# Projecting an even layer's queries and pool gate beside its attention heads

## The chip, the cores and the metric

The kernel runs on one core of one Trainium2 chip. The metric is device time in microseconds (us). In this text TensorE (PE) is the matmul engine, the vector engine (DVE), ScalarE (ACT) and GpSimd (POOL) are the other engines, and SyncE (SP) issues the loads of the weights. All engines run their own instruction streams in order and meet at semaphores.

## The reference, cut to what matters

Two blocks follow each other on a sequence of 1024 tokens of width 1024, all in float32. The change touches the first layer of the second block only, the "even" layer:

```python
h = rmsnorm(x, g_norm)
proj = h @ w_in
qk, v_a, x_b, q_m, z = jnp.split(proj, cuts, axis=-1)
a_out = dilated_attention_mixer(qk, v_a, cos, sin)     # 4 heads, 3 dilated groups each
b_out = multiscale_pool(x_b, w_pool, pool_scale)       # means over 2, 4, 8, 16 tokens, then a mix
m_out = memory_attention(q_m, mem_n, w_mem_kv)         # 4 heads over 256 memory rows
y = jnp.concatenate([a_out, b_out, m_out], axis=-1) * jax.nn.silu(z)
return x + y @ w_out
```

Each of the three parts of y is 512 wide. z has a part of 512 for each: one for the attention heads ("head z", one tile of 128 columns a head), one for the pool ("pool z"), one for the memory attention ("even memory z"). q_m is called "even q".

## The kernel before, in words

**Dense matmuls.** Every projection is cut into tiles of 128 output columns. A tile is computed in two halves of 512 tokens, half b in PSUM bank b, by `dense_half` (line 343 is its matmul). Weights and activations are split into a high and a low part, so that each of the eight k-steps of a half is three matmuls: 24 matmuls a half tile, 12 for an output projection with four k-steps. SyncE loads the weights of a tile into one of two slots, GpSimd splits them (lines 2671 and 2676). Only banks 0 and 1 serve dense work, so a half tile can start when the half before it in the same bank has been taken out (semaphores `dense_free`). `project` evicts with ScalarE (line 398), `add_out` adds to the running sum with the vector engine (line 491), `gate_z` takes Silu on ScalarE (line 424), multiplies and splits into y_hi and y_lo on the vector engine (lines 435 to 439). `project_away` evicts with ScalarE into a staging tile and stores it to the DRAM tensor `away`; `room` waits until the store before it has landed.

**The plan.** The program is a list of sections. In each section there are three threads of stages, "dense", "aux" and "side". A stage has a planned length in us and a generator for each engine that takes part; the generator yields fractions of that length. `play` merges the threads of a section, engine by engine, by these planned times: they set only the order of the instructions in each engine's stream, not when they run. A stage also waits for the other engines to have ended the stages before it in its thread. The planned length of a dense stage is 1.3 us for each k-step, times a pace; a pace over 1 thins the dense matmuls out among the other work.

**The even layer.** Four heads h follow each other, one section a head. The dense thread holds head z of h, and head v and the six tiles of queries and keys of h + 1 (`project_head`, at `HEAD_PACE`). The side thread holds the join of head h - 1 and `rope`, the rotary step of head h + 1 on the vector engine, one pass of four instructions (lines 2095 to 2098) for each of the six tiles. The aux thread holds three groups of dilated attention (`attention`: scores line 889; bias and maximum lines 942 and 945 on the vector engine; exponentials line 917 on ScalarE; the sums' copy line 961; transposes line 902; the copy of those on ScalarE line 927; values line 2159), and then the start of `dilated_join`: maxima are spread to all tokens by 48 matmuls, copied, compared, the sums are spread by 48 more (line 2185 for both), and weighted sums are taken (line 2227). The rest of the join (line 2236 to 2251: reciprocals, products, the split into y_hi and y_lo) runs at the start of the next head's section. Heads 0 and 2 use tiles of `acc`, heads 1 and 3 tiles of `wrk` (`wt(j)`); tiles 9 and 10 of `wrk` hold the rotary tables; `acc` 7 holds the head's values by token.

Head 3 has no next head. Its dense thread holds head z and the four tiles of pool x at pace 1. After the last join come two sections. The first has even q (into `acc` 4 to 7), the pool's weights, the pool's sums on the vector engine (`p_dve`, lines 2325 to 2330), and the reading back of x from DRAM in two halves of 2 MB. The second has output A (the heads' part of the output projection, eight tiles of four k-steps), the pool's mix (line 2359, and line 2366 on ScalarE) and pool z with its gate. Then comes output B (the pool's part) beside the memory attention (its values are transposed by line 1772), whose keys and values are fetched from `away` first.

In an ordinary section the lines that keep the order are of this form:

```python
stage("pool weights", 5.0, act=p_load)
stage("pool sums", 26.0, dve=p_dve)
```

Of the kernel before, what the change touches and what calls it, by code (L numbers as in the profile page):

```python
# [52 lines left out]
HEAD_PACE = 1.3  # L53
# [109 lines left out]
def _hybrid(nc, ctx, A, out):  # L163
# [315 lines left out]
    def add_out(name, r, y_ready, sum_there=None, old=None, new=None):  # L479
# [3 lines left out]
        def f_dve(dve):  # L483
            if sum_there:
                sum_there(dve)
# [628 lines left out]
    away = nc.dram_tensor("away", [48, P, T], F32, kind="Internal").ap()  # L1114
# [14 lines left out]
    def project_away(name, r, bias, func=None, pace=AHEAD_PACE):  # L1129

        at = next_away[0]
# [5 lines left out]
        def f_act(act):  # L1137
            for j in range(r.n):
                for b in range(2):
# [4 lines left out]
                    ins = nc.scalar.activation(wt(10, b), ps[:, b, :], f if bias or f != ACT.Identity else ACT.Copy,  # L1144
# [3 lines left out]
                    send(act, away[at + j, :, b * HALF:(b + 1) * HALF], wt(10, b), b)  # L1148
# [787 lines left out]
    x_is_back = sig.take("x_is_back", 1)  # L1936
# [182 lines left out]
    v_tok = acc[:, 7, :]  # L2119

    def dilated_group(h, g):
        q_t, k_t, v_t = head_tile(h, g), head_tile(h, 3 + g), head_tile(h, 6)
# [11 lines left out]
        def vt_act(act):  # L2134
            nc.scalar.activation(v_tok, ps[:, 2:4, :].rearrange("p a w -> p (a w)"), ACT.Copy)
# [127 lines left out]
    rope(0, r_qk, 55.4)  # L2263
    for h in range(4):
# [12 lines left out]
        if h < 3:  # L2277
# [4 lines left out]
            rope(h + 1, r_qk, 11.8 if h else 20.8, HEAD_PACE)  # L2282
        else:
# [4 lines left out]
            project("pool x", r_px, acc_at, before=lambda act, j, b: head_free(act, 4))  # L2288
# [19 lines left out]
    def x_upper(act):  # L2308
        act.wait_ge(join_done.sem, join_done.nth(3))
        load(act, wrk[:, 4:8, :], x_fm.rearrange("k p t -> p k t")[:, 4:8, :])  # L2310
    on("side")
    stage("last head joined", 22.0)
    stage("upper half of x back", 0.5, act=x_upper)
    on("aux")

    def p_dve(dve):
        ch = chains["dve"]
        for i in range(4):
# [3 lines left out]
            x, src, s = acc[:, i, :], acc[:, i, :], 1  # L2322
# [8 lines left out]
    stage("pool weights", 5.0, act=p_load)  # L2331
# [13 lines left out]
    def first_sum(j, b):  # L2345
        return acc_at(j, b) if j < 4 else wt(j, b)
# [386 lines left out]
```

## Time and profile before

| | us |
|---|---|
| median of 3 runs | 3864.75 (3854.51 to 3866.74) |
| span of the profiled execution | 3856.7 |
| TensorE matmul busy in it | 3463.8 (90%) |
| vector engine busy | 1803.7 (47%) |
| GpSimd busy | 1581.2 (41%) |
| ScalarE busy | 908.5 (24%) |
| mean granted TensorE clock | 0.951 of full speed |

The page shows no time of the profiled execution other than its span, from first to last instruction. Times in rows are us from the span's start. In a timeline a row is: start, length, engine, line, operation, output<-input, shape, count, and in brackets the idle time of the engine just before it with what ended it; neighbouring instructions of one kind are merged into one row. A row of the windows view is: the stretch, its length, busy time (and instructions) of PE, of its weight loads, of DVE, of ACT and of POOL, then the granted TensorE clock as a share of full speed (0.50 is 1.2 GHz, 1.00 is 2.4 GHz), the mean busy share of the 16 DMA engines, and the GB/s that they moved. DVEq, ACTq and PEq are the engines' sequencers.

### The profile page before, as it was taken

The numbers are of one execution on the slowest core, as the hardware profiler recorded it, in microseconds if no ns is written. First come the engines' busy times: TensorE is split into PE (matmuls) and PEld (weight loads), VectorE is DVE, ScalarE is ACT, GpSimd is POOL, SyncE is SP. The second block draws the span as 40 slices with busy tenths as digits, with TensorE's granted clock in tenths as the row PEclk, the third lists the DMA queues.
The fourth block names the chain that finished last, engine by engine and source line by source line (L and its number), as shares of the span: only waits on it lengthen the run. The fifth ranks groups of instructions, "written<-read, shape, count | busy, mean of one in ns | idle before, by whom it ended". The sixth has DMA issues, their size and how long they took to land.

```text
span 3856.7 us, 43293 instructions
## 1 busy us (share of the span) xinstructions
PE 3463.8 (90%) x16228; PEld 2777.9 (72%) x16228; DVE 1803.7 (47%) x2368; ACT 908.5 (24%) x1689; POOL 1581.2 (41%) x2013
## 2 busy tenths in 40 slices
PE   7998899978978999979899898889868989999988
PEld 6777888867865667757677577777756767678867
DVE  5763323236794454653523546474543344222333
ACT  3232212122002342323112322222221122210021
POOL 3544832204692224533354254243313434334523
PEclk9999999979999999989999999899979999999999
DMA  3122321102222012121112110000002101111211
GB/s 112 50 71 66 104 66 55 55 6 77 53 84 76 20 31 66 39 93 41 46 47 88 69 44 28 23 28 28 28 12 79 55 23 48 46 54 37 82 36 66
DMA packets 300658, 205.30 MB, mean 53 GB/s; under 512 B 25749, under 2 KB 277657, under 8 KB 300473
## 3 DMA queue, kind: packets, MB, share of 16 engines
q1 hardware_dynamic: 271241, 132.77, 12.5%
q10 hardware_dynamic: 29232, 69.95, 5.0%
q8 instruction: 129, 2.11, 0.2%
q14 instruction: 56, 0.46, 0.0%
HBM read 173.06 MB, written 29.63 MB: 53 GB/s over the span
## 4 chain that ended last, share of the span: by engine, by line
PE 61%; DVE 15%; ACT 4%; POOL 4%; issue 2%; PEld 1%; ACTq 1%; DMA 1%; PEldq 1%; DVEq 0%; POOLq 0%; SPq 0%
PE ps L343 45%; PE ps L1417 4%; PE ps L889 3%; DVE wrk L753 3%; POOL w_lo L2676 2%; ACT wrk L917 2%; PE ps L902 1%; POOL w_hi L2671 1%; PE ps L1788 1%; DVE wrk L942 1%; PE ps L2159 1%; DVE small L945 1%; PE ps L779 1%; DVE wrk L732 1%; PEld ps L2185 1%
## 5 line engine op out<-in xcount | busy, mean ns | idle before, releaser
L2671 POOL TENSOR_TENSOR w_hi<-w_raw,pool_one 128x256 fp32r<-128x256 f32 x1004 | 688.9, 715 | 2223.1 <-PE ps L343 2190.8
L343 PE MATMUL ps<-h_hi,w_hi 128*128 128x512 f32 x2928 | 1207.1, 412 | 83.2 <-POOL w_lo L2676 23.8
L343 PE MATMUL ps<-h_lo,w_hi 128*128 128x512 f32 x2928 | 1154.3, 394 | 0.0
L343 PE MATMUL ps<-h_hi,w_lo 128*128 128x512 f32 x2928 | 1154.0, 394 | 0.0
L2676 POOL TENSOR_TENSOR w_lo<-w_raw,w_hi 128x256 fp32r<-128x256 f32 x1004 | 893.4, 918 | 23.2
L343 PEld LDWEIGHTS ps<-h_hi,w_hi 128*128 128x128 f32 x2928 | 558.4, 191 | 258.7 <-issue 100.8
L343 PEld LDWEIGHTS ps<-h_hi,w_lo 128*128 128x128 f32 x2928 | 557.5, 190 | 121.4
L343 PEld LDWEIGHTS ps<-h_lo,w_hi 128*128 128x128 f32 x2928 | 559.9, 191 | 113.7 <-issue 9.4
L343 PE MATMUL ps<-y_hi,w_hi 128*128 128x512 f32 x704 | 290.8, 413 | 30.9 <-issue 30.1
L343 PE MATMUL ps<-y_hi,w_lo 128*128 128x512 f32 x704 | 277.5, 394 | 0.0
L343 PE MATMUL ps<-y_lo,w_hi 128*128 128x512 f32 x704 | 277.3, 394 | 0.0
L753 DVE SCALAR_TENSOR_TENSOR wrk<-wrk,cols 128x1023 f32<-128x1023 f32 (+29 forms) x144 | 211.9, 1537 | 0.9 <-DVE acc L469 0.2
L343 PEld LDWEIGHTS ps<-y_hi,w_hi 128*128 128x128 f32 x704 | 134.1, 190 | 75.4 <-issue 49.3
L1417 PE MATMUL ps<-wrk 128*128 128x128 f32 x1216 | 171.7, 293 | 16.6 <-DVE wrk L1517 7.7
L1417 PEld LDWEIGHTS ps<-wrk 128*128 128x128 f32 x1216 | 159.6, 205 | 34.3 <-DVE wrk L1517 17.0
L343 PEld LDWEIGHTS ps<-y_lo,w_hi 128*128 128x128 f32 x704 | 134.3, 191 | 29.7 <-issue 3.6
L343 PEld LDWEIGHTS ps<-y_hi,w_lo 128*128 128x128 f32 x704 | 133.9, 190 | 28.9
L473 DVE TENSOR_TENSOR wrk<-ps,wrk 128x512 f32<-128x512 f32 x64 | 44.1, 689 | 225.2 <-PE ps L343 224.5
L457 ACT ACTIVATE wrk<-ps,cols 128x512 f32<-128x512 f32 x80 | 55.1, 689 | 374.9 <-PE ps L343 332.9
L889 PE MATMUL ps<-wrk 128*128 128x128 f32 (+3 forms) x416 | 97.9, 389 | 45.9 <-ACT wrk L917 33.3
L889 PEld LDWEIGHTS ps<-wrk 128*128 128x128 f32 (+1 forms) x416 | 79.2, 232 | 64.8 <-ACT wrk L917 39.1
L927 ACT ACTIVATE wrk<-ps 128x1024 f32<-128x1024 f32 (+1 forms) x64 | 61.4, 959 | 258.2 <-PE ps L902 258.2
(358 smaller groups left out, 3798.6 us busy)
## 6 DMA issues: line engine op xcount, KB each, us to landing
w_raw<-in_w_in SPq DMA_DIRECT2D x87, 512.0 KB
w_raw<-in_even_w_in SPq DMA_DIRECT2D x48, 512.0 KB
away<-wrk ACTq DMA_DIRECT2D x80, 256.0 KB, 2.0
wrk<-away ACTq DMA_DIRECT2D x32, 512.0 KB
w_raw<-in_odd_w_in SPq DMA_DIRECT2D x32, 512.0 KB
wrk<-in_x ACTq DMA_DIRECT2D x16, 512.0 KB, 8.1
w_raw<-in_w_br SPq DMA_DIRECT2D x32, 256.0 KB
w_raw<-in_even_w_out SPq DMA_DIRECT2D x24, 256.0 KB
```

Source lines behind the costliest of these rows:

```text
L343: mm = nc.tensor.matmul(ps[:, b, 0:n], w[:, slot, k, :], rhs(part, k, b), start=(k == 0 and q == 0), stop=(k == nk - 1 and q == 2))
L457: nc.scalar.activation(wt(gt, b), ps[:, b, :], ACT.Sigmoid, bias=gate_bias(i)).then_inc(dense_free[b], 1)
L473: nc.vector.tensor_tensor(wt(gt, b), ps[:, b, :], wt(gt, b), ALU.mult).then_inc(dense_free[b], 1)
L732: ch.link(nc.vector.reciprocal(wt(rs, i % 2), wt(rs, i % 2)))
L753: ins = nc.vector.scalar_tensor_tensor(dsts[i][:, s:T], tiles[i][:, 0:T - s], w, dsts[i][:, s:T], ALU.mult, ALU.add)
L779: mm = nc.tensor.matmul(ps[:, 4 + b, :], ones, tile(k, b), start=(k == 0), stop=(k == nk - 1))
L889: mm = nc.tensor.matmul(S[:, u, c], l, r, start=True, stop=True)
L917: ins = nc.scalar.activation(SB[:, u, lo:256], src, ACT.Exp, bias=nmx[:, u:u + 1], scale=1.0 if has_bias else scale, accum_out=den[:, u:u ...
L927: nc.scalar.activation(PB[:, 0:nkb], PT[:, 0:nkb], ACT.Copy).then_inc(pt_ready.sem, 1)
L1417: mm = nc.tensor.matmul(four(dst)[:, h, :], lhsT(h), rhs(h), start=True, stop=True)
L2671: ins = nc.gpsimd.tensor_tensor(hi, raw, one[:, 0:2], ALU.mult)
L2676: ins = nc.gpsimd.tensor_tensor(lo, raw, hi.bitcast(F32), ALU.subtract)
```

## The change

- In the sections of heads 0 to 2 the dense thread gets two more tiles each, behind the queries and keys of the next head: even q's first two tiles, its last two, and pool z's first two (with Silu). They are evicted into a free part of y_hi (`y_spare_hi[:, 3]`) and stored to `away`, which grows to 64 tiles. `HEAD_PACE` goes from 1.3 to 1.1.
- In head 3 pool x goes to `acc` 4 to 7 at pace 1.4; behind it the lower half of x is loaded into `acc` 0 to 3, and the last two tiles of pool z are projected and stored, at pace 1.4. The head's values by token go to `y_spare_hi[:, 3]`, since `acc` 7 is taken.
- The section of even q falls away. Output A follows the last join. ScalarE issues the upper half of x ahead of the pool's weights. The pool's sums run beside output A; behind them ScalarE fetches even q into `acc` 4 to 7 and pool z's tiles into `wrk` 8, 10, 9 and 8 again (the third after the pool's mix, the fourth after the first tile's gate).
- The pool's gate is one multiplication for a tile on the vector engine; the split into y_hi and y_lo goes half tile by half tile on ScalarE and the vector engine once output A has read the old parts.

```diff
-HEAD_PACE = 1.3
+HEAD_PACE = 1.1
...
             for j in range(r.n):
                 for b in range(2):
                     yield when(r, j, b)
+                    if sum_there and b == 0:
+                        sum_there(dve, j)
...
+            on("dense")
+            first, func = ((C2_Q, None), (C2_Q + 2 * P, None), (C2_Z + W, lambda j: ACT.Silu))[h]
+            at_early.append(project_away("ahead", run(1, *both(w2, first)), None, func, HEAD_PACE,
+                                         lambda b: y_spare_hi[:, 3, b * HALF:(b + 1) * HALF]))
...
-            project("pool x", r_px, acc_at, before=lambda act, j, b: head_free(act, 4))
+            project("pool x", r_px, lambda j, b: acc_at(4 + j, b), before=lambda act, j, b: head_free(act, 4), pace=1.4)
+            def x_lower(act):
+                act.dma_start(acc[:, 0:4, :], x_fm.rearrange("k p t -> p k t")[:, 0:4, :]).then_inc(x_lower_in, 16)
+            stage("lower half of x back", 0.5, act=x_lower)
+            at_early.append(project_away("pool z ahead", run(1, *both(w2, C2_Z + W + 2 * P)), None,
+                                         lambda j: ACT.Silu, 1.4))
+            stage("stored", 1.0, act=stored_away)
...
-    project("even q", run(2, *both(w2, C2_Q)), lambda j, b: acc_at(4 + j, b), before=lambda act, j, b: head_free(act, 4))
+    r_oa = run(4, *both(w2o[0], 0), 4, 4)
+    add_out("even out A", r_oa, lambda pe, k, b: pe.wait_ge(join_done.sem, join_done.nth(3)),
+            x_there, first_sum, first_sum)
+    pool_z = (8, 10, 9, 8)
+    def pool_z_load(act, j):
+        act.dma_start(wt(pool_z[j]), away[at_early[2 + j // 2] + j % 2]).then_inc(pool_z_in[j], 16)
+    def parts_act(act):
+        for i in range(8):
+            yield i / 9
+            act.wait_ge(pgated.sem, pgated.nth(i % 4))
+            out_ready(act, r_oa.t0 + 7, 1)
+            nc.scalar.activation(half_y(y_hi, i), wt(i % 4, i // 4), ACT.Copy).then_inc(prounded.sem, 1)
+    def parts_dve(dve):
+        for i in range(8):
+            yield (i + 0.9) / 9
+            dve.wait_ge(prounded.sem, prounded.nth(i))
+            nc.vector.tensor_tensor(half_y(y_lo, i), wt(i % 4, i // 4), half_y(y_hi, i).bitcast(F32),
+                                    ALU.subtract).then_inc(p_done.sem, 1)
+    stage("pool in parts", 8.0, ("act", "dve"), act=parts_act, dve=parts_dve)
...
     def p_load(act):
+        act.wait_ge(join_done.sem, join_done.nth(3))
+        act.dma_start(wrk[:, 4:8, :], x_fm.rearrange("k p t -> p k t")[:, 4:8, :]).then_inc(x_upper_in, 16)
         load(act, wt(9)[:, 0:HALF].rearrange("p (g d) -> p g d", g=4),
              A["even_w_pool_2"][0].rearrange("g c d -> c g d"))
...
-    stage("pool weights", 5.0, act=p_load)
-    stage("pool sums", 26.0, dve=p_dve)
+    stage("pool weights, upper half of x back", 5.0, act=p_load)
+    stage("pool sums", 22.0, dve=p_dve)
+    def q_back(act):
+        for j in range(4):
+            act.dma_start(acc[:, 4 + j, :], away[at_early[j // 2] + j % 2]).then_inc(even_q_in, 16)
+        pool_z_load(act, 0)
+        pool_z_load(act, 1)
+    stage("even q and pool z back", 0.5, act=q_back)
...
+        pool_z_load(act, 2)
+        yield 0.95
+        act.wait_ge(pgated.sem, pgated.nth(0))
+        pool_z_load(act, 3)
+    def pg_dve(dve):
+        for j in range(4):
+            yield (2 * j + 3) / 10 if j < 3 else 0.99
+            dve.wait_ge(ptaken.sem, ptaken.nth(2 * j + 1))
+            dve.wait_ge(pool_z_in[j], 16)
+            nc.vector.tensor_tensor(wt(j), wt(j), wt(pool_z[j]), ALU.mult).then_inc(pgated.sem, 1)
-    stage("pool mix", 20.0, pe=p_pe, act=p_act)
-    p_done = gate_z("pool z", run(2, *both(w2, C2_Z + W)), wt, None, 10,
-           o_ready=lambda j, b: (ptaken.sem, ptaken.nth(2 * j + b)))
+    stage("pool mix", 14.0, pe=p_pe, act=p_act, dve=pg_dve)
...
-    add_out("even out B", run(4, *both(w2o[1], 0), 4, 4), gated_in(p_done), None, first_sum, first_sum)
+    add_out("even out B", run(4, *both(w2o[1], 0), 4, 4), halves_in(p_done), None, first_sum, first_sum)
```

## Rows read from the trace of the kernel before

**Rows 1.** The page: the span, and the chain that ended last by line.

```profile
span 3856.7 us, 43293 instructions
...
PE ps L343 45%; PE ps L1417 4%; PE ps L889 3%; DVE wrk L753 3%; POOL w_lo L2676 2%; ACT wrk L917 2%; PE ps L902 1%; POOL w_hi L2671 1%; PE ps L1788 1%; DVE wrk L942 1%; PE ps L2159 1%; DVE small L945 1%; PE ps L779 1%; DVE wrk L732 1%; PEld ps L2185 1%
```

**Rows 2.** Windows by stage: head 1, then head 3.

```profile
2400.80:2561.70 160.90, 139.04 (x704) 117.58 (x704) 95.47 (x109) 41.49 (x82) 62.90 (x66) 0.93 0.09 27
...
2722.10:2872.40 150.30, 111.60 (x561) 96.47 (x560) 56.45 (x78) 35.82 (x76) 27.99 (x42) 0.83 0.07 21
```

**Rows 3.** Timeline of TensorE in head 1: the instructions with idle before them.

```profile
2433.97 3.79 PE L889 MATMUL ps<-wrk 128*128 128x128 f32 x16 [8.74 <-ACT wrk L917]
...
2473.22 4.13 PE L889 MATMUL ps<-wrk 128*128 128x128 f32 x16 [2.64 <-ACT wrk L917]
...
2494.28 1.97 PE L902 MATMUL ps<-cst,wrk 128*128 128x128 f32 x8 [3.64 <-DVE small L961]
...
2515.72 1.16 PE L889 MATMUL ps<-wrk 128*128 128x128 f32 x8 [1.15 <-ACT wrk L917]
...
2528.88 0.66 PE L902 MATMUL ps<-cst,wrk 128*128 128x128 f32 x4 [1.05 <-DVE small L961]
...
2554.56 7.15 PE L2185 MATMUL ps<-cst,small 128*128 128x128 f32 x48 [2.95 <-DVEq L2614]
```

**Rows 4.** Timeline of the vector engine: the last join and the pool's sums.

```profile
2872.49 3.44 DVE L2227 TENSOR_TENSOR wrk<-ps,wrk 128x1024 f32<-128x1024 f32 x3 [7.29 <-PEq L2614]
...
2898.02 1.23 DVE L2251 TENSOR_TENSOR y_lo<-wrk,y_hi 128x1024 fp32r<-128x1024 f32 x1
2902.38 0.15 DVE L2325 COPY wrk<-acc 128x1 f32<-128x1 f32 x1 [3.13 <-ACTq L2614]
...
2923.54 0.59 DVE L2330 TENSOR_TENSOR wrk<-small,acc 128x16 f32<-128x16 f32 x1
```

**Rows 5.** Timeline of TensorE: even q's second tile, output B's start, the memory attention's start.

```profile
2903.18 0.76 PE L343 MATMUL ps<-h_hi,w_hi 128*128 128x512 f32 x1 [19.34 <-ACT acc L398]
...
3033.31 0.47 PE L343 MATMUL ps<-y_hi,w_hi 128*128 128x512 f32 x1 [0.26 <-issue]
...
3040.24 1.04 PE L1772 MATMUL ps<-cst,wrk 128*128 128x128 f32 x8
```

**Rows 6.** Timeline of ScalarE and its queue after the last join.

```profile
2902.43 1.09 ACT L398 ACTIVATE acc<-ps 128x512 f32<-128x512 f32 x2 [34.17 <-DMA wrk<-in_even_w_pool]
...
2915.76 0.60 ACT L398 ACTIVATE acc<-ps 128x512 f32<-128x512 f32 x1 [4.84 <-PE ps L343]
2915.86 0.38 ACTq L980 DMA_DIRECT2D wrk<-x_fm  x1
```

**Rows 7.** Timeline of TensorE in output A: the first and third mix.

```profile
2939.16 1.02 PE L2359 MATMUL ps<-wrk 128*128 128x512 f32 x2
...
2945.03 1.02 PE L2359 MATMUL ps<-wrk 128*128 128x512 f32 x2
```

**Rows 8.** Timeline of the vector engine: ends of two rotary passes, plain and by residue.

```profile
2482.70 0.01 DVE L2095 LOAD_MASK_SELECT y_spare<-acc  x1 [9.34 <-ACT acc L2073]
...
2487.16 1.64 DVE L2098 TENSOR_TENSOR acc<-acc,y_spare 32x1024 f32<-32x1024 f32 x1
...
2554.60 1.32 DVE L2095 STREAM_SHUFFLE y_spare<-acc 32x1024 f32<-32x1024 f32 x1
...
2560.23 1.64 DVE L2098 TENSOR_TENSOR acc<-acc,y_spare 32x1024 f32<-32x1024 f32 x1
```

**Rows 9.** Timeline of ScalarE at head 3's first exponentials.

```profile
2749.32 0.60 ACT L398 ACTIVATE acc<-ps 128x512 f32<-128x512 f32 x1 [11.86 <-DVEq L2252]
2749.94 1.28 ACT L917 ACT_TABLE_LOAD   x1
```

**Rows 10.** Windows while a 2 MB half of x is loaded.

```profile
2920.00:2922.00 2.00, 2.00 (x10) 1.66 (x9) 1.93 (x4) 0.60 (x1) 2.00 (x2) 1.00 1.03 424
2922.00:2924.00 2.00, 2.00 (x11) 1.65 (x10) 1.93 (x3) 0.00 (x0) 1.92 (x2) 1.00 0.47 193
```

More of the change, by code:

```diff
@@ L1127, in room, with project_away @@
             act.wait_ge(away_done[b], 16 * naway[b])
-    def project_away(name, r, bias, func=None, pace=AHEAD_PACE):
+    def project_away(name, r, bias, func=None, pace=AHEAD_PACE, staging=None):
+        staging = staging or (lambda b: wt(10, b))
         at = next_away[0]
@@ L2134, in vt_act @@
         def vt_act(act):
+            if (h, g) == (3, 0):
+                room(act, 0)
+                room(act, 1)
             nc.scalar.activation(v_tok, ps[:, 2:4, :].rearrange("p a w -> p (a w)"), ACT.Copy)
@@ L2306, in p_load @@
         loads_done(act)
[L2308 to L2314, printed above, removed]
     def p_dve(dve):
@@ L2330, in p_dve @@
             ch.link(nc.vector.tensor_tensor(wt(i)[:, 0:16], small[:, 64:80], x[:, 0:16], ALU.subtract))
-    stage("pool weights", 5.0, act=p_load)
-    stage("pool sums", 26.0, dve=p_dve)
-    def x_restore(act):
-        load(act, acc[:, 0:4, :], x_fm.rearrange("k p t -> p k t")[:, 0:4, :])
-        yield 0.95
-        loads_done(act)
-        act.drain().then_inc(x_is_back.sem, 1)
-    stage("x back", 10.0, act=x_restore)
-    section()
-    on("dense")
-    def first_sum(j, b):
-        return acc_at(j, b) if j < 4 else wt(j, b)
-    add_out("even out A", run(4, *both(w2o[0], 0), 4, 4),
-            lambda pe, k, b: pe.wait_ge(join_done.sem, join_done.nth(3)),
-            lambda dve: dve.wait_ge(x_is_back.sem, x_is_back.nth(0)), first_sum, first_sum)
-    on("aux")
-    pooled = sig.take("pool_out", 8)
-    ptaken = sig.take("pool_taken", 8)
+    stage("pool weights, upper half of x back", 5.0, act=p_load)
[6 more added lines that the diff above has]
+    stage("even q and pool z back", 0.5, act=q_back)
     def p_pe(pe):
@@ L2367, in p_act, with even_q_there, pool_parted @@
                                  scale=col("even_pool_scale_2", i // 2)).then_inc(ptaken.sem, 1)
-    stage("pool mix", 20.0, pe=p_pe, act=p_act)
-    on("dense")
-    p_done = gate_z("pool z", run(2, *both(w2, C2_Z + W)), wt, None, 10,
-           o_ready=lambda j, b: (ptaken.sem, ptaken.nth(2 * j + b)))
+        pool_z_load(act, 2)
[9 more added lines that the diff above has]
+    stage("pool mix", 14.0, pe=p_pe, act=p_act, dve=pg_dve)
     section()
     on("dense")
-    add_out("even out B", run(4, *both(w2o[1], 0), 4, 4), gated_in(p_done), None, first_sum, first_sum)
+    add_out("even out B", run(4, *both(w2o[1], 0), 4, 4), halves_in(p_done), None, first_sum, first_sum)
     on("aux")
     fetch("even k v", [(8, at_kv[1]), (9, at_kv[1] + 1)], 6.0)
+    def even_q_there(pe):
+        pe.wait_ge(even_q_in, 64)
+    def pool_parted(eng):
+        eng.wait_ge(p_done.sem, p_done.nth(7))
+    stage("even q there", 0.1, pe=even_q_there, act=pool_parted, dve=pool_parted)
     memory_attention("even", lambda h: acc[:, 4 + h, :], 8, 9, 0, 1, us=75.0)
```

27 lines of the change are left out of this document (19 added, 8 removed).

## The prediction

> **What bounds the kernel now.** I read the page first: the largest entry of the chain that ended last is TensorE's line 343, the dense matmuls [rows 1]. So a change pays where TensorE idles or runs slowly, and the next view is the windows by stage: four stretches of attention heads 0 to 3, the last join, output A, pool z, output B. In head 1 TensorE is busy 139.0 of 160.9 us at a granted clock of 0.93; in head 3, 111.6 of 150.3 at 0.83 [rows 2]. Head 2 repeats head 1. The timeline of head 1 names the idle: 8.74, 2.64, 3.64, 1.15, 1.05 and 2.95 us, 20.2 together [rows 3]. The clock's 7% of 160.9 is 11 us, of which I put 8 on work behind the gaps (the last spread, 7.15 us, is such work) and the rest in the gaps. Idle and slow work together are 28 us a head.
>
> Next the timeline of the vector engine at the last join: it works from 2872.49 to 2899.25, and the pool's sums begin 3.13 us later [rows 4]. TensorE does one tile of even q there and then stands 19.34 us [rows 5], because ScalarE's queue holds the wait for the join and the pool's weights ahead of even q's evictions [rows 6]. From the join's end (call it J, 2899.3) to output B's first matmul at 3033.31 [rows 5] 134.0 us pass: the rest of even q, output A with the pool's mix, pool z.
>
> **Units.** A dense half tile is 24 matmuls in 4.84 + 0.60 = 5.44 us from eviction to eviction [rows 6], 0.227 each. The plan interleaves by two k-steps, 6 matmuls, which I call a chunk: 1.36 us. A tile is 8 chunks, 10.9 us. A half tile of an output projection, 12 matmuls, is 2.72 us.
>
> **Part 1: six tiles move into heads 0 to 2, two into head 3.** That is 16 chunks, 21.8 us, per head, four evictions of 0.6 us, and four stores issued by ScalarE, which is busy 41 of 161 us there. The loads and splits of the weights move with the tiles: GpSimd is busy 63 us for eight tiles, so two more make it 79 of 160 [rows 2]. To see where the chunks land I counted due times in the plan. At pace 1.1 a chunk of queries and keys is due each 1.43 us instead of 1.69. Against before, seven single chunks are added between attention steps, three more while the maxima are joined, three between the last spreads and three behind them, ahead of the next head's z.
>
> The gaps then stand as follows.
> - 8.74: TensorE waits for the previous head's join, a chain on the vector engine like that of rows 4. The three leftover chunks (4.1) go into it, and the last rotary pass no longer stands ahead of that chain (about 1): 3.7 left.
> - 2.64 takes one chunk: 1.3 left. But two chunks ahead of it, and a rotary pass now due before group 0's last copy, delay that step by 3 to 4 us.
> - 3.64 came from a rotary pass that had waited 9.34 us for its tile [rows 8]. At the new pace the tile is there a step earlier; the gap closes and some 5 us come back, slow work included.
> - 1.15 fills. In group 2 two rotary passes now stand ahead of the vector engine's copy of the sums (line 961), which releases TensorE's transposes. A pass is four instructions, 6.1 us plain or 7.3 by residue [rows 8]; the chunks beside them cover all but 2.0 and 4.7 us, against 1.05 before.
> - 2.95 closes and the spreads regain full clock, but the three chunks between them hold the weighted sums back by 4.1.
>
> Walked through step by step, the period from last spread to last spread goes from 160.9 to about 169: **+8 us for each of heads 1 and 2, +10 for head 0**, which has no join gap to fill; 26 together. Bounds per head: 0 (all 21.8 fit into the 28) and 21.8 (nothing fits). Head 3: pool x is stretched to pace 1.4, so chunks leave the first half, where they held the chain, and stand beside steps of the second half that had none. Some 10 us gained up to group 1 are mostly given back where the chunks are longer than group 2's gaps: **-3**, bounds -11 and +10.
>
> One charge of that walk is ScalarE's table. Pool z is evicted with Silu between exponentials, so two loads stand ahead of head 3's second exponential of group 2. A load's row is 1.28 us and begins 0.02 us after the eviction before it ends [rows 9]; two make 2.6, and they are in the -3. The Trainium skill (ScalarE: Activation LUTs, "What ACT_TABLE_LOAD costs") puts a switch at about 2.66 us, a drain of some 1.38 included; by that rule the sum would be 2.7 us worse. The row shows no drain of that size ahead of the load, so I keep the row.
>
> **Part 2: from J to output B.** With even q gone TensorE stands through the whole join; that costs nothing by itself, since output A needs the join. After J:
> - ScalarE issues the upper half of x (2 MB) before the pool's weights, in one queue. Before, the sums followed the join by 3.13 us [rows 4]. A 2 MB load issued at 2915.86 [rows 6] kept the queue moving data until about 2923 [rows 10], 7 us. No row shows whether the second transfer waits for the first; bounds 3.1 and 9.3. I take 9.3, as the 2 MB load alone held the DMA engines at 1.03 of their time [rows 10].
> - The pool's sums (21.7 us, [rows 4]) wait for those weights on the vector engine, and 15 of output A's 16 additions are behind them in its order. With two PSUM banks TensorE stalls after a few halves. Blocks of 3.0, 4.5, 5.7 and 8.5 us alternate with two or three additions of 0.69: the sums end at J+38.4, tile 4 at J+40.
> - Tiles 5 to 7 (six halves, 16.3 us) and eight mixes end at J+63.6. A mix adds 0.9 us: two mixes and three chunks (4.08) took 5.87 [rows 7].
> - Even q (2 MB) is fetched ahead of pool z in the same queue from J+38.5 on. At 3.5 us a MB the first z tiles land at J+49 to 51, just ahead of the additions queued behind their gates. The third is loaded after the last mix, at J+60.4, and lands at J+63.5; gates of 1.23 us and the last additions end at J+67.5.
> - The roundings run on ScalarE beside this; the differences (0.69) feed output B's k-steps (0.68). With 1.3 us for a cold clock, which the wait of 19.34 also brought, output B starts at **J+70**; before, J+134.0.
> - The memory attention's first transposes came 6.9 us behind output B's start [rows 5]. Its fetch is now issued behind eight roundings: 8.3, so 1.4 more.
>
> Saved: 134.0 - 70 - 1.4 = **62.6 us**. Bounds: 69 (weights land at once) and 56 (every load a third slower). From there on nothing changes.
>
> **Sum.** 26 - 3 - 62.6 = -39.6. Against the profiled execution's span of 3856.7 [rows 1] that is 3817. The page gives no other time of that execution; the median of the runs shown, 3864.75, lies 8.0 above its span, and I carry the difference over: **3825 us**. About 0.3% (11.6 us) is what a measurement of this kernel tells from no change.
>
> **The rivals.**
> - *The heads swallow their tiles whole.* 28 us are free and 21.8 come in; against it, the gaps are not where the chunks fall, and two new ones arise. -62.6 - 3 = -65.6: 3799. Chance 0.20.
> - *Heads 0 to 2 swallow nothing:* 139 of 161 busy looks like an engine that is the bound. +65.4 - 65.6 = 0: 3865. Against it, the 8.74 and 2.95 gaps take seven chunks or more. Chance 0.10.
> - *Slower: the chunks sit on the attention chain of all four heads.* Place: between scores, exponentials and transposes, whose order on TensorE is fixed, so that the idle moves along with the chain. Price 64 x 1.36 = 87, against 62.6: +24, 3889. It decides from 46 of the 64 chunks on; my walk leaves 23 us, some 17. Chance 0.05.
> - *A wait takes the place of the removed one:* refetched tiles come late, and the vector engine, in order, holds output A's additions behind a gate. At twice the time per MB the two loads cost 15 more: 3840. Chance 0.05.
> - The likeliest, heads at 4 to 14 us each: 0.60, own range 3809 to 3843.
>
> **How the numbers follow.** Faster: 0.60, 0.20, 0.05 and 0.02 of the second rival's spread, 0.87. Same: 0.06 of the second. Slower: 0.05 and its last 0.02, 0.07. The range 3796 to 3850 holds the likeliest, the first and the fourth, and leaves out most of the other two.
>
> **What would show it.** Right: last spread to last spread of heads 1 and 2 about 169 us, with gaps of about 2 and 5 us ahead of group 2's transposes, released by line 961; the pool's sums 9 us after the join; output B's first matmul 70 us after it; the third pool z tile the last to land. Wrong: heads of 160 or 180 us, sums 3 us after the join, or output B not before J+80.

## The result, and the profile after

The changed kernel takes 3852.68 us (median of 14 runs, 3844.83 to 3864.67) against 3864.72 for the kernel before beside it (14 runs): ratio 0.9975, 95% interval 0.9963 to 0.9986, some 10 us (5 to 14) where 40 were forecast. The forecast range, 3796 to 3850, does not hold the time. The sign was right; three quarters of the gain are missing.

The page of the changed kernel, its span and the chain that ended last (against [rows 1]):

```profile
span 3843.1 us, 43289 instructions
...
PE ps L343 45%; PE ps L1418 3%; PE ps L889 3%; DVE wrk L753 3%; POOL w_lo L2724 2%; POOL w_hi L2719 1%; PE ps L902 1%; PEld ps L343 1%; ACT wrk L917 1%; PE ps L1789 1%; PEld ps L2187 1%; PE ps L2161 1%; PEldq L2662 1%; PE ps L779 1%; DVE wrk L732 1%
```

The chain still names line 343 at 45%, so the page tells nothing of where the gain went. Of the 13.6 us between the two spans, 7.0 arise ahead of head 0, in work that the change does not touch: values turned at 2259.11 instead of 2266.12, most of it between 600 and 900 us, where the granted clock was 0.95 here and 0.92 in the profile of before. In the eighteen profiled runs below this mark lies between 2259 and 2275, without regard to the change. So stages are compared, each from its own start (line numbers have moved: spreads are now line 2187, values 2161, transposes of v 2130, the split of the weights 2719 and 2724).

| us | before | after | difference | forecast |
|---|---|---|---|---|
| head 0, values turned to last spread | 134.6 | 153.1 | +18.5 | +10 |
| head 1, last spread to last spread | 161.0 | 177.5 | +16.6 | +8 |
| head 2 | 160.4 | 177.4 | +17.0 | +8 |
| head 3 | 150.3 | 152.4 | +2.1 | -3 |
| join's end to output B (after: from output A's first matmul, 0.2 us behind the join) | 134.0 | 73.8 | -60.2 | -64.0 |
| output B to memory attention's transposes | 6.9 | 8.8 | +1.8 | +1.4 |

The section after the join did nearly what was forecast; the heads took 54 us, not 23. Together the stages of the table give -4, and the last join -1.4, at the low end of the 5 to 14 us of the medians. Windows of head 1, head 3 and of the join's end to output B in the changed kernel; the first two answer to [rows 2]:

```profile
2412.20:2589.70 177.50, 159.57 (x801) 133.69 (x800) 97.12 (x107) 43.34 (x86) 74.04 (x80) 0.95 0.12 36
...
2767.20:2919.50 152.30, 130.09 (x674) 110.26 (x674) 60.84 (x77) 42.76 (x84) 46.29 (x56) 0.93 0.14 45
...
2945.10:3018.90 73.80, 57.72 (x208) 42.66 (x209) 40.81 (x54) 9.21 (x15) 29.89 (x32) 0.92 0.32 114
```

In head 1 TensorE is busy 20.5 us longer, as it must be with two tiles more, but its idle time has fallen only from 21.9 to 17.9. The timeline of TensorE in head 1 names that idle, against [rows 3] (the last row shown is the last spread, which ends the period):

```profile
2446.57 3.78 PE L889 MATMUL ps<-wrk 128*128 128x128 f32 x16 [5.38 <-ACT wrk L917]
...
2475.48 1.20 PE L2130 MATMUL ps<-cst,wrk 128*128 128x128 f32 x8 [1.55 <-issue]
...
2491.14 2.25 PE L889 MATMUL ps<-wrk 128*128 128x128 f32 x8 [2.18 <-ACT wrk L917]
...
2529.03 1.16 PE L889 MATMUL ps<-wrk 128*128 128x128 f32 x8 [0.71 <-ACT wrk L917]
...
2532.51 0.66 PE L902 MATMUL ps<-cst,wrk 128*128 128x128 f32 x4 [0.93 <-DVE small L961]
...
2549.22 1.11 PE L902 MATMUL ps<-cst,wrk 128*128 128x128 f32 x4 [5.57 <-DVE small L961]
...
2552.69 1.87 PE L2161 MATMUL ps<-wrk,acc 128*128 128x128 f32 x8
...
2587.77 1.95 PE L2187 MATMUL ps<-cst,small 128*128 128x128 f32 x16
```

The gaps of 3.64 and 2.95 us are gone and the 8.74 has shrunk to 5.38. The gap of 5.57 ahead of group 2's second transposes is new at this size, and work behind it is slow: the values of line 2161 take 1.87 us where 1.05 is their length in the same group's first half. The vector engine just ahead of that gap:

```profile
2540.81 0.01 DVE L2095 LOAD_MASK_SELECT y_spare<-acc  x1 [2.92 <-ACT acc L2073]
...
2542.21 2.35 DVE L2096 TENSOR_TENSOR acc<-acc,wrk 32x1024 f32<-32x1024 f32 x1
...
2546.91 1.64 DVE L2098 TENSOR_TENSOR acc<-acc,y_spare 32x1024 f32<-32x1024 f32 x1
2548.58 0.58 DVE L961 COPY small<-small 128x4 f32<-128x4 f32 x1
```

ScalarE's last exponential for that copy had ended at 2542.10:

```profile
2541.91 0.19 ACT L917 ACTIVATION_READ_ACCUMULATOR wrk<-wrk,small 128x1 f32 x1
```

So the copy came 6.5 us late, behind a rotary pass that had itself waited 2.92 us for its tile.

After the last join, the vector engine (against [rows 4]): end of the join, first and last row of the pool's sums, first and third gate of pool z:

```profile
2943.70 1.23 DVE L2253 TENSOR_TENSOR y_lo<-wrk,y_hi 128x1024 fp32r<-128x1024 f32 x1
...
2953.89 0.15 DVE L2370 COPY wrk<-acc 128x1 f32<-128x1 f32 x1 [2.55 <-ACTq L2662]
...
2986.47 0.58 DVE L2375 TENSOR_TENSOR wrk<-small,acc 128x16 f32<-128x16 f32 x1
...
2998.05 1.45 DVE L2410 TENSOR_TENSOR wrk<-wrk 128x1024 f32<-128x1024 f32 x1 [0.27 <-DMA wrk<-away]
...
3013.60 1.23 DVE L2410 TENSOR_TENSOR wrk<-wrk 128x1024 f32<-128x1024 f32 x1 [6.86 <-DMA wrk<-away]
```

and TensorE's first matmul of output A, of output B, and the memory attention's transposes (against [rows 5]):

```profile
2945.10 0.77 PE L343 MATMUL ps<-y_hi,w_hi 128*128 128x512 f32 x1 [25.56 <-DVEq L2254]
...
3018.92 0.77 PE L343 MATMUL ps<-y_hi,w_hi 128*128 128x512 f32 x1 [5.33 <-DVE y_lo L2348]
...
3027.68 1.06 PE L1773 MATMUL ps<-cst,wrk 128*128 128x128 f32 x8 [0.23 <-issue]
```

The sums follow the join by 9.0 us, and the third pool z tile is the last that a gate waits for (6.86 us), much as the sign-posts said.

### The profile page after: what moved, and what is told of

Its sections match the earlier page's. It is cut to its first block, busy times and chain, and to the rows that moved or that the text cites. A ratio compares the mean times of both kernels' runs of the same rounds, so it can differ in the third digit from the quotient of the medians.

```text
span 3843.1 us, 43289 instructions
## 1 busy us (share of the span) xinstructions
PE 3454.5 (90%) x16228; PEld 2764.2 (72%) x16228; DVE 1810.1 (47%) x2356; ACT 917.0 (24%) x1701; POOL 1588.2 (41%) x2013
## 3 DMA queue, kind: packets, MB, share of 16 engines
q1 hardware_dynamic: 271241, 132.77, 12.5%
## 4 chain that ended last, share of the span: by engine, by line
PE 60%; DVE 15%; POOL 4%; ACT 4%; issue 2%; PEld 2%; DMA 1%; ACTq 1%; PEldq 1%; DVEq 0%; POOLq 0%; SPq 0%
PE ps L343 45%; PE ps L1418 3%; PE ps L889 3%; DVE wrk L753 3%; POOL w_lo L2724 2%; POOL w_hi L2719 1%; PE ps L902 1%; PEld ps L343 1%; ACT wrk L917 1%; PE ps L1789 1%; PEld ps L2187 1%; PE ps L2161 1%; PEldq L2662 1%; PE ps L779 1%; DVE wrk L732 1%
## 5 line engine op out<-in xcount | busy, mean ns | idle before, releaser
L1418 PE MATMUL ps<-wrk 128*128 128x128 f32 x1216 | 165.4, 286 | 16.4 <-DVE wrk L1518 7.7
L1418 PEld LDWEIGHTS ps<-wrk 128*128 128x128 f32 x1216 | 153.6, 198 | 34.0 <-DVE wrk L1518 16.9
L889 PEld LDWEIGHTS ps<-wrk 128*128 128x128 f32 (+1 forms) x416 | 77.8, 227 | 58.0 <-ACT wrk L917 33.2
```

The costliest lines, as they stand in the source:

```text
L889: mm = nc.tensor.matmul(S[:, u, c], l, r, start=True, stop=True)
L1418: mm = nc.tensor.matmul(four(dst)[:, h, :], lhsT(h), rhs(h), start=True, stop=True)
```

## The experiments

Open was what the heads pay for. Three theories stood against each other: A, the rotary passes stand in the wrong place on the vector engine; B, TensorE is full and the tiles cost their own length; C, GpSimd's splits slow the join. All stages are in this table, by the same marks as above (J: first matmul of output A; the runs named "before" have the old section behind the heads). A ratio is to the kernel before on the same chip, with its 95% interval; a bare time is one run. Stages repeat closely where the code is the same: heads 0 and 1 take 152.9 to 153.1 and 177.4 to 177.5 us in after, e5 and e6. So stages of single runs are compared, and single times are not.

| run | heads 0, 1, 2, 3 | sum | J to output B | time |
|---|---|---|---|---|
| before | 134.6, 161.0, 160.4, 150.3 | 606.3 | | 3864.7 |
| after | 153.1, 177.5, 177.4, 152.4 | 660.4 | 73.8 | 0.9975 (0.9963 to 0.9986) |
| e3 before, pace 1.1 | 149.1, 170.8, 170.6, 150.5 | 641.0 | | 3888.9 |
| e16 before, 1.1, passes placed | 137.3, 160.2, 158.7, 150.2 | 606.4 | | 3866.8 |
| e10 before, pace 1.2 | 135.9, 158.9, 158.6, 150.2 | 603.6 | | 3862.5 |
| e1 passes 2.5 later | 148.3, 173.4, 172.4, 152.5 | 646.5 | 69.6 | 0.9943 (0.9926 to 0.996) |
| e13 passes placed | 141.5, 165.7, 165.4, 150.6 | 623.2 | 73.4 | 0.9883 (0.9857 to 0.9908) |
| e9 as e1, tiles at 1.5 | 148.5, 170.2, 168.8, 149.2 | 636.7 | 73.5 | 3833.4 |
| e15 as e13, tiles at 1.5 | 141.9, 162.1, 163.0, 149.8 | 616.8 | 69.4 | 3813.8 |
| e2 pace 1.3 | 140.9, 170.9, 170.7, 160.4 | 642.9 | 74.3 | 3840.4 |
| e8 pace 1.2, passes placed | 138.2, 162.0, 162.4, 153.0 | 615.7 | 69.6 | 0.9854 (0.9834 to 0.9874) |
| e4 pair in the join | 152.9, 177.4, 173.1, 149.9 | 653.2 | 75.0 | 0.9976 (0.9965 to 0.9986) |
| e5 pool weights early | 152.9, 177.4, 177.5, 155.7 | 663.4 | 68.4 | 3858.4 |
| e6 pool z in own tiles | 152.9, 177.4, 177.6, 152.3 | 660.1 | 70.6 | 3846.0 |
| e7 e1, e4, e5, e6 together | 148.2, 173.5, 170.4, 154.3 | 646.4 | 67.1 | 0.99 (0.9874 to 0.9926) |
| e11 e8 with e5, e6 | 138.2, 162.0, 162.5, 159.8 | 622.5 | 68.0 | 0.9852 (0.9825 to 0.9879) |
| e12 same at pace 1.15 | 138.4, 160.2, 159.1, 152.4 | 610.0 | 65.7 | 0.9828 (0.9804 to 0.9851) |
| e14 e12, later wait | 138.1, 160.1, 160.2, 151.1 | 609.5 | 65.6 | 0.9831 (0.9803 to 0.9859) |

**The pace without the tiles.** Kernel before:

```diff
-HEAD_PACE = 1.3
+HEAD_PACE = 1.1
```

> The kernel before with HEAD_PACE 1.1 instead of 1.3, without any of the moved tiles. Theory A: two rotary passes come ahead of the sums' copy in group 2 here too, with fewer chunks to cover them; last spread to last spread of heads 1 and 2 rises from 160.9 to some 165. Theory B: the pace by itself is worth nothing, 160 to 161, and all of the 17 us is the tiles' own. Theory C: the join's vector instructions are slow only where splits fall beside them.

The four heads rose by 34.7 us and the kernel to 3888.9, without one matmul added. B is out: the pace alone makes 34.7 of the changed kernel's 54.1, and the tiles add 19.4, where their own length is 87. A had the sign, at less than half the size (165 expected in a head, 170.8 measured). TensorE in head 1 of this run, at group 2's second transposes, the second spread of maxima and the first of the sums:

```profile
2545.49 1.11 PE L902 MATMUL ps<-cst,wrk 128*128 128x128 f32 x4 [5.56 <-DVE small L961]
...
2558.53 3.83 PE L2185 MATMUL ps<-cst,small 128*128 128x128 f32 x32
...
2574.05 1.19 PE L2185 MATMUL ps<-cst,small 128*128 128x128 f32 x4 [11.69 <-DVEq L2614]
```

The 5.56 us gap is the changed kernel's. The 11.69 is what pace 1.1 leaves where the maxima are joined; in the changed kernel the tiles fill it.

**The passes alone, without and with the tiles.** The dense work stays at 1.1; the order of TensorE, ScalarE and GpSimd is unchanged to the instruction, only the vector engine's passes move:

```diff
-            rope(h + 1, r_qk, 11.8 if h else 20.8, HEAD_PACE)
+            rope(h + 1, r_qk, 14.8 if h else 23.8, 1.15)
```

> The kernel before, without the moved tiles, at pace 1.1 with the same places of the passes. With the passes due at pace 1.1 it took 170.8 for a head, at 1.3 160.9. If the passes' places are what pace 1.1 cost: 158 to 161. If the closer chunks cost by themselves: 164 or more.

606.4 against 641.0, and against 606.3 before: in sum, all that pace 1.1 cost were the passes' places. TensorE in head 1 of this run at the same two steps:

```profile
2537.97 0.60 PE L902 MATMUL ps<-cst,wrk 128*128 128x128 f32 x4
...
2563.45 8.54 PE L2185 MATMUL ps<-cst,small 128*128 128x128 f32 x48 [10.99 <-DVEq L2614]
```

and the vector engine, where the copy now comes ahead of the fifth pass:

```profile
2536.61 0.70 DVE L961 COPY small<-small 128x4 f32<-128x4 f32 x1 [3.81 <-ACT wrk L917]
...
2542.13 0.01 DVE L2095 LOAD_MASK_SELECT y_spare<-acc  x1 [0.21 <-issue]
```

> The changed kernel, dense work at pace 1.1 as it was made, with the rotary passes alone at the due times of the run at pace 1.15: each one stands behind the copy that TensorE or the next group waits for, the third also behind the sorting of the values by residue, the sixth behind the joint maximum. If the passes' places are the whole difference: heads 1 and 2 at 160 to 163, the four heads at 615 or less against the changed kernel's 660. If the number of chunks ahead of each step counts as well: about 166, the 3.1 and 1.4 us gaps of the first experiment closed and their half clock, and 625 to 635.

With the tiles the same edit takes the heads from 660.4 to 623.2, 37.2 us, and the kernel to 3815.17 (ratio 0.9883), 45 us (35 to 55) below before, where 40 were forecast for the change as made. What is left of 177.5 in head 1 is 165.7, where the second of the two expectations stood. The rest over e16, 16.9 us in four heads, is the tiles' own.

A smaller shift, tried first, shows that each place counts:

```diff
-            rope(h + 1, r_qk, 11.8 if h else 20.8, HEAD_PACE)
+            rope(h + 1, r_qk, 14.3 if h else 23.3, HEAD_PACE)
```

> The changed kernel with the rotary passes of heads 0 to 2 due 2.5 us later in the plan, nothing else. On the vector engine four of the six passes of a head then stand one place later: the first and third behind the copy of the second values, the fourth and fifth behind the copy of the sums (line 961) in group 2. Theory A (passes in the wrong place): the gaps of 1.55, 0.93 and 5.57 us in a head close, and the half clock behind the last one goes too; last spread to last spread of heads 1 and 2 falls from 177.5 to about 169, all three heads together by some 25 us. Theory B (TensorE is full): 16 chunks of 1.36 us have to go in and the idle only moves to other places; 176 or more. Theory C (GpSimd's splits beside the join cost the difference): the join's vector instructions stay at 1.5 to 1.65 us instead of 1.23, and the period falls by no more than 3.

173.4, not 169: the 5.57 gap closed, but the third pass now stood ahead of the sorting of the values by residue (line 2124) and left 3.1 us of idle ahead of group 2 (its scores start 6.0 us later than in e13), and the fifth ahead of the copy of the second values (line 2171, taken at 2555.02, right behind that pass) left 1.4 ahead of the spread of the maxima.

**Where the chunks stand.** The moved tiles at pace 1.5, so that more of them is left for the join's gap, with either place of the passes:

```diff
-            at_early.append(project_away("ahead", run(1, *both(w2, first)), None, func, HEAD_PACE,
+            at_early.append(project_away("ahead", run(1, *both(w2, first)), None, func, 1.5,
```

> The changed kernel with the late passes of the first experiment, queries and keys still at pace 1.1, but the two moved tiles at pace 1.5, so that some seven of their chunks instead of three are left for the gap in which TensorE waits for the join. Theory (a chunk is free in that gap and costs 1.36 us ahead of a step that did not wait): heads 1 and 2 fall from 173.4 to 168 or 169 with the first scores' gap closed from 5.4 to near 0. Rival (what pace 1.2 gave came from the queries and keys, not from the tiles' place): 172 or more.

In the next text "the first kernel of this call" is e13.

> Passes as in the first kernel of this call, and the moved tiles at pace 1.5, so that seven of their chunks and not three lie in the join's gap. If a chunk in that gap is free and one ahead of a step is not: 3 to 4 us a head less than the first kernel of this call. If the passes are all: no less.

3.2 and 3.6 us less in heads 1 and 2 with the poor places (173.4 and 172.4 to 170.2 and 168.8), 3.6 and 2.5 with the good ones; e9's 168 or 169 came in head 2 alone. The times do not tell e15 (3813.84, one run) from e13 (3810.54 to 3819.72). The scores that wait for the join, which these texts call the first scores, are those of group 0's second half. Their wait in head 1, in the run of e13 and then in that of e15:

```profile
2446.26 3.68 PE L889 MATMUL ps<-wrk 128*128 128x128 f32 x16 [5.36 <-ACT wrk L917]
```

```profile
2451.60 2.05 PE L889 MATMUL ps<-wrk 128*128 128x128 f32 x16 [1.28 <-ACT wrk L917]
```

Three chunks (4.1 us) went into that gap, and the scores start at 34.33 us after the last spread in both: they cost nothing there. The scores' own 3.68 us, slow behind the gap, are 2.05 without it.

**Other paces.** The changed kernel with `HEAD_PACE` 1.3, and with 1.2 and each pass behind its copy:

```diff
-HEAD_PACE = 1.1
+HEAD_PACE = 1.2
...
-            rope(h + 1, r_qk, 11.8 if h else 20.8, HEAD_PACE)
+            rope(h + 1, r_qk, 12.3 if h else 21.3, HEAD_PACE)
```

> The changed kernel with HEAD_PACE back at 1.3: the tiles stay in the heads, the rotary passes go back to the places that they had before the change, and more of the dense chunks are left for the end of a head. Theory A: the 5.57 us gap goes, the gap of 3.64 before the second transposes of group 1 comes back, last spread to last spread about 172. Theory B: 177, as many chunks go in. Theory C: the splits fall elsewhere, so the join's instructions can be back at 1.23 us with some 3 us less.

> The changed kernel with HEAD_PACE 1.2 and the rotary passes due 0.5 us later, so that none of them stands ahead of a copy of the sums in group 2. Pace 1.1 took 177.5 for a head, with late passes 173.4; pace 1.3 took 170.9, and handed 10 us to head 3. Theory A, revised (a dense chunk costs where it is put ahead of a step of the attention that was not waiting, and nothing in a gap): heads 1 and 2 at 167 to 170, head 3 at 152 to 156, the four heads together 638 or less against 660 and 646.5 with late passes. Theory B (the tiles cost what they cost): between the two paces, 171 to 173 a head, no better in sum than 643.

At 1.3 heads 1 and 2 take 170.9 and 170.7, near theory A's 172, and the gap ahead of group 1's second transposes is back (3.65). Twelve chunks are left behind the last spread, more than the join's gap holds, and head 3 pays 8 us over the changed kernel. At 1.2 eight are left, the first scores come 3.8 us later than in before and everything behind catches up: 162.0. The expectation of 167 was too high.

> The kernel before, without the moved tiles, at HEAD_PACE 1.2 with the rotary passes due 0.5 us later. It measures what the tiles cost at this pace: with them heads 1 and 2 took 162.0 and 162.4. If the heads really swallow the tiles, 158 to 162 here; if the good part of pace 1.2 lies in the queries and keys alone, 150 or less.

The same two numbers in the kernel before give 603.6, and 158.9 and 158.6 in heads 1 and 2, as expected of heads that swallow the tiles. The eight tiles, 87 us of chunks, thus cost 12.1 us in e8: the heads swallow 75 of the 87. e12, at pace 1.15, lies only 6.4 over e10, but it differs from e10 in its pace, passes and loads too.

**Two tiles in the last join.** Head 2's pair goes to the dense thread of head 3, behind a stage of 11 us without work:

```diff
+            stage("last weights taken", 11.0)
+            at_early.append(project_away("pool z in the join", run(1, *both(w2, C2_Z + W)), None,
+                                         lambda j: ACT.Silu, 1.0))
+            at_early[2:] = at_early[3], at_early[2]
```

> The changed kernel with head 2's two tiles of pool z projected during the last join, where TensorE stands idle for 25.6 us, instead of in head 2. Theory A and B both: head 2 without the tiles takes some 165 instead of 177.5, and the two tiles (21.8 us) lie beside the join. Where they part is the join: if nothing is slowed, last spread to output A's first matmul stays at 25.6 us and the kernel gains 12 to 14 us; theory C has the join's vector instructions go from 1.23 us towards 1.65 where GpSimd splits the two tiles' weights, +2 to +4 us there. A rival to all: output A's own weights are split late, and its first matmul comes 5 us or more after the join.

TensorE at the last join of this run, the pair's first matmul and output A's:

```profile
2926.17 0.47 PE L343 MATMUL ps<-h_hi,w_hi 128*128 128x512 f32 x1 [0.23 <-issue]
...
2952.26 0.47 PE L343 MATMUL ps<-y_hi,w_hi 128*128 128x512 f32 x1 [4.07 <-DVEq L2254]
```

The pair hides there: the join takes 26.3 us instead of 25.6. But head 2 gave back only 4.3 us, not 12.5. The expected number had charged the pair with what the passes cost: e3's head 2, with these passes and no tile, takes 170.6, and this one 173.1. The four heads are 7 us shorter, of which the ratio shows nothing (its interval is 4 us either way, and J to output B is 1.2 longer).

**The loads after the join.** The pool's weights loaded behind pool x, in head 3; and pool z fetched ahead of even q, into `wrk` 8 and 10 and `acc` 4 and 5 (the first two tiles of even q follow the fourth rounding):

```diff
             stage("lower half of x back", 0.5, act=x_lower)
+            stage("pool weights", 0.5, act=pool_weights)
...
+        return (wt(8), wt(10), acc[:, 4, :], acc[:, 5, :])[j]
...
+            if i == 3:
+                q_load(act, 0)
+                q_load(act, 1)
```

> The changed kernel with the pool's weights loaded in head 3 instead of behind the upper half of x. Theory: the sums waited 8.8 us after the join only because they stand behind that small load in ScalarE's queue; now they begin within 1 us of the join, and output B follows the join by 66 to 68 us instead of 73.8. Rival: the section is bound by what comes behind (halves of output A in two PSUM banks, tiles of pool z on their way), and output B stays at 72 or more.

The vector engine's first row of the sums in this run (join's end 2961.70):

```profile
2962.78 0.15 DVE L2373 COPY wrk<-acc 128x1 f32<-128x1 f32 x1 [1.08 <-ACTq L2665]
```

The sums start 1.1 us after the join, and output B follows by 68.4, 5.4 less than in the changed kernel. Head 3 gave 3.3 of it back. ScalarE's rows say why: the weights now stand behind the lower half of x, 2 MB, in the same queue, and ScalarE waits for them in the middle of group 2:

```profile
2884.45 0.39 ACTq L980 DMA_DIRECT2D wrk<-in_even_w_pool  x1
...
2892.91 0.60 ACT L927 ACTIVATE wrk<-ps 128x512 f32<-128x512 f32 x1 [6.37 <-DMA wrk<-in_even_w_pool]
```

> The changed kernel with all four tiles of pool z fetched ahead of even q, the third and fourth into tiles of acc that the sums have freed; the first two tiles of even q follow behind the fourth rounding. Theory: the third gate no longer waits 6.9 us for a tile that could only be loaded after the last mix; output B follows the join by 68 to 69 us instead of 73.8. Rival: the mixes and output A's own halves end at join + 64.5 to 68 anyway, and the gain is 2 us or less; or even q, now last in the queue, holds the memory attention's first scores back and takes the gain again.

The third and fourth gates wait for no tile any more:

```profile
3011.26 1.23 DVE L2414 TENSOR_TENSOR wrk<-wrk,acc 128x1024 f32<-128x1024 f32 x1
...
3016.19 1.22 DVE L2414 TENSOR_TENSOR wrk<-wrk,acc 128x1024 f32<-128x1024 f32 x1
```

70.6, two thirds of the expected gain. All four edits together, with the passes of e1:

> The changed kernel with the rotary passes due 2.5 us later, head 2's two tiles of pool z in the last join, the pool's weights loaded in head 3 and pool z in tiles of its own. If the four gains add up by stages: heads 0 to 3 some 18 us shorter, last join +1, join to output B 10 to 12 shorter, together 27 to 30 us below the changed kernel, about 3824. If the section after the join is bound by one thing, its two edits give 6 together and the whole 21 to 24, about 3830.

67.1 behind J, but the heads were those of e1 and the pair's 7 us did not come on top; 3829.07, the second of the two expectations.

**The best version.** Both loads with pace 1.2, with 1.15 and the passes of e13, and with ScalarE's wait for the weights moved to the end of head 3 (`stage("pool weights there", 0.1, act=loads_done)` behind `stored`):

> Pace 1.2 with late passes, and both edits of the section after the join: the pool's weights loaded in head 3, pool z in tiles of its own. By stages: heads as with pace 1.2 alone (138, 162, 162, 153), join to the memory attention's first transposes 75 instead of 79 us; 3803 to 3804. If head 3 pays for the early load, as a single look at that edit suggested (155.7 against 152.4), 3807 and no gain.

> The same as the run with pace 1.2 and both loads, at pace 1.15, with the passes in the same places of the vector engine's order. Six chunks instead of eight are left for the join's gap of 6.4 chunks, and two more stand ahead of the attention's steps. Theory: the same within 2 us a head; if the chunks ahead of steps are what costs, 2 to 3 us a head more, some 3812.

> The run at pace 1.15 with both loads, ScalarE waiting for the pool's weights at the end of head 3 instead of right behind their issue, where they stand behind 2 MB of x in the queue. If that wait held head 3: 2 to 3 us less there, 150, and 3792. If it was hidden: no difference.

At pace 1.2 ScalarE waits 7.37 us for the weights, TensorE stands 3.59 us behind that wait, and head 3 takes 159.8, so the loads gained nothing. At 1.15 it is 152.4, and with the later wait 151.1; the times, 3794.76 and 3797.5 (ratios 0.9828 and 0.9831), do not tell e12 and e14 apart. Both are 63 to 66 us below before (by the medians and by the ratios) and some 55 below the change as made. Windows of head 1 and of J to output B in e14:

```profile
2407.90:2568.10 160.20, 154.58 (x801) 129.73 (x800) 93.17 (x107) 43.80 (x86) 64.16 (x81) 0.99 0.13 40
...
2904.90:2970.50 65.60, 55.64 (x209) 41.39 (x209) 39.62 (x54) 7.49 (x12) 28.28 (x31) 0.94 0.33 111
```

Head 1 has 5.6 us of idle left in 160.2, at a clock of 0.99.

## Why the prediction was wrong

**The step that failed** is the walk through heads 0 to 2, at "in group 2 two rotary passes now stand ahead of the vector engine's copy of the sums", charged with gaps of 2.0 and 4.7 us. The place, the cause and the releaser were right, and so were the gaps in sum: 0.93 and 5.57. But a gap was taken for the price. TensorE's steps in head 1, in us from the end of head 0's last spread to the step's first matmul, tell what the passes' places cost (after and e13 differ in nothing else):

| step | before | e16 | after | e13 | after less e13 |
|---|---|---|---|---|---|
| scores that wait for the join | 33.2 | 32.7 | 34.4 | 34.3 | 0.0 |
| v turned for group 1 | 57.8 | 60.0 | 63.3 | 60.6 | 2.6 |
| v turned for group 2 | 104.7 | 101.7 | 105.6 | 103.2 | 2.4 |
| group 2's first transposes | 117.3 | 115.3 | 120.3 | 116.8 | 3.5 |
| group 2's second transposes | 128.1 | 126.2 | 137.0 | 127.7 | 9.3 |
| spread of the maxima | 132.6 | 132.1 | 145.3 | 133.6 | 11.8 |
| end of the last spread | 160.9 | 160.2 | 177.5 | 165.7 | 11.8 |

The first pass costs 2.4 us up to group 2, the fourth 1.1, the fifth 5.8, and the slow work behind its gap 2.5: TensorE's granted clock is 0.69 there, from the second transposes to the spread of the maxima, and 1.00 in e13. So in group 2 the passes' places cost 9.4 us, for gaps of 6.5. The fifth pass itself took 7.7 us, near the 7.3 of the prediction, behind its wait of 2.92 us for its own tile. The runs that move nothing but the passes put their places at 34.6 us in four heads without the tiles (e3 to e16) and 37.2 with them (after to e13).

The walk's own sum shows it too. Its gaps after the change, 3.7, 1.3, 2.0 and 4.7, are 11.7 together, 8.5 less than before's 20.2. The 21.8 us of chunks less these are 13.3, so its +8 must also take 5.3 us of slow work back. In head 1 the gaps were 5.38, 1.55, 2.18, 0.71, 0.93 and 5.57, 16.3 together, and TensorE worked 20.5 us longer, so only 1.3 came back: 4.6 and 4.0 us make the 8.6 by which head 1 missed. With the passes placed (e13) TensorE works 155.9 us in head 1 and not 159.6, and stands 9.9 us and not 17.9.

**The tiles** cost 19.4 us at the passes' poor places (e3 to after) and 16.9 at good ones (e16 to e13). In head 1 they cost 5.5 at the good places, of which 4.0 arise between the spread of the maxima and the end of the last spread, where the walk had charged 4.1 for three chunks. The walk's 23 were for tiles and passes together, so that 16.9 is near to it is partly luck. The first rival, heads that swallow their tiles whole, is not reached either: 12.1 us remain in e8.

**The 3.64 gap** closed as forecast, but the closer chunks took back what it gave: the four heads of e16 are 0.1 us from before.

**The scores that wait for the join.** The walk had 3.7 us of gap left; 5.38 were, 1.7 of the 4.6 above, because the join ran longer (below).

**Head 3:** forecast -3, measured +2.1; with the passes placed +0.3. The two table loads are in it. ScalarE at the first of them back to the exponentials:

```profile
2880.78 0.60 ACT L1145 ACTIVATE wrk<-ps 128x512 f32<-128x512 f32 x1
2881.41 0.33 ACTq L1121 DMA_DIRECT2D away<-wrk  x1
2881.77 1.28 ACT L917 ACT_TABLE_LOAD   x1 [0.39 <-ACT wrk L1145]
```

The load is 1.28 us and begins 0.39 behind the eviction, 0.33 of which are the store's issue, and the exponential behind it begins 0.02 us after it ends; the 1.28 of the forecast held. The Trainium skill (ScalarE: Activation LUTs, "What ACT_TABLE_LOAD costs") gives about 1.28 us for the load, as the row does, and some 2.7 with a drain; the row leaves no room for a drain of that size.

**Part 2** came out 3.8 us short in the profiled run: 73.8 for 70. Of the two bounds for the weights, 3.1 and 9.3 us, the larger held: the sums started 9.0 after the join, and in e5 ScalarE's wait for the same small load ended 8.5 us after its issue behind another 2 MB. The term that missed is the blocks of sums and additions: the sums ended 42.1 us after the join and not 38.4. Six more runs of the same section took 69.4 to 74.3, and the clock granted to TensorE tells two kinds of them apart:

| run | J to output B | clock, J+13 to J+18 | clock, J+42 to J+48 |
|---|---|---|---|
| after | 73.8 | 0.75 | 0.72 |
| e13 | 73.4 | 0.72 | 0.72 |
| e9 | 73.5 | 0.71 | 0.72 |
| e2 | 74.3 | 0.76 | 0.72 |
| e1 | 69.6 | 1.00 | 1.00 |
| e15 | 69.4 | 1.00 | 1.00 |
| e8 | 69.6 | 1.00 | 1.00 |

A half tile of output A starts in or at each of these stretches, behind a wait: 3.07 and 4.12 us in after, 2.41 and 1.87 us in e1. From its start to the next half's take 4.0 and 4.8 us in after, 2.9 and 3.3 in e1. That is 2.7 of the 4 us, read from rows and not tried. The forecast had charged a low clock once, with 1.3, ahead of output B. e6 has 0.75 and 0.72 in the same stretches, like after, so its gain of 3.2 us is not this difference; e5 has no low clock in the first of them, so its 5.4 hold a part of it.

**The sum with the measured price.** 10 us of gain as made and 37 from the passes are 47; e13 measured 45 (35 to 55). The forecast of 40 lies in that interval: it is near the time of a kernel whose passes stand behind the awaited copies, which is not the kernel that was made.

## What to carry to other kernels

A pace that is turned to make room for dense work also moves whatever takes its due times from it. When a plan is retimed, list on each in-order engine what now stands ahead of each awaited instruction, and price it by how late the awaited one becomes, the wait of the intruder for its own input and the slow work behind the gap included. When a change brings less than it should, try its parts on the kernel before as well: the pace alone, without the moved work, showed in one run where the gain had gone.

## What the runs showed of the hardware

The vector engine and GpSimd slow each other. In head 1 of the changed kernel a split falls beside the join; three of the join's rows on the vector engine:

```profile
2434.78 1.64 DVE L2249 TENSOR_TENSOR acc<-acc 128x1024 f32<-128x1024 f32 x1
...
2438.12 1.11 DVE L2252 CAST y_hi<-acc 128x1024 fp32r<-128x1024 f32 x1
2439.26 1.65 DVE L2253 TENSOR_TENSOR y_lo<-acc,y_hi 128x1024 fp32r<-128x1024 f32 x1
```

and GpSimd's splits of two tiles, the first beside the join's weighted sums, the second beside these products:

```profile
2416.73 2.42 POOL L2719 TENSOR_TENSOR w_hi<-w_raw,pool_one 128x256 fp32r<-128x256 f32 x4 [10.53 <-PE ps L343]
...
2428.26 5.40 POOL L2719 TENSOR_TENSOR w_hi<-w_raw,pool_one 128x256 fp32r<-128x256 f32 x4 [5.26 <-PE ps L343]
```

In the last join, with GpSimd idle, the last of these products takes 1.23 us (the row at 2943.70), and four parts of a split take 2.42 or 5.40 us. From reciprocal to last product the join of head 0 took 20.1 us of the vector engine in the changed kernel and 17.1 before: theory C's 3 us, a sixth of a head's loss, read from rows and not tried by itself. e13 has the same slow rows (1.65 us for the last product), so these 3 us belong to the tiles' price and not to the passes'. The Trainium skill (SBUF — State Buffer, "SBUF: two separate sides") says that a vector instruction with two inputs in SBUF and a GpSimd one that reads SBUF take the same port pair in turn, one blocking the other; the rows agree that the two slow each other, with 0.3 to 0.4 us added to each product and the split's time doubled. That one blocks the other throughout they do not show: the split takes 2.42 us where it is not slowed, and the products done beside it some 4.1 (an estimate from their times in the last join), more than the 5.40 together.
